# GpSimd instead of VectorE forms the low digits of column-split feed-forward tiles

**Profile.** The page is one execution under the profiler, slowest core; times in us unless marked ns, Lnnn a source line. Parts: engine busy times, 40 slices in busy tenths (PEclk is TensorE's granted clock), DMA queues, the critical chain, the costliest instruction groups (busy, mean ns, idle before and its releaser), DMA issues.

```text
span 1445.8 us, 20133 instructions
## 1 busy us (share of the span) xinstructions
PE 1414.5 (98%) x8416; PEld 1188.4 (82%) x8416; DVE 1092.6 (76%) x1326; ACT 815.7 (56%) x998; POOL 289.4 (20%) x109
## 2 busy tenths in 40 slices
PE   7999999999999999999999999999999999999997
PEld 5788888888877788888889788688888888888886
DVE  5337667989952365859999769878998857689988
ACT  4565636666445553646657356656666326277662
POOL 4598150000028695410000000000000005000000
PEclk9999999999999999999999999999999999999999
DMA  8833336555546642445756443305565453155551
GB/s 306 302 122 122 139 128 222 204 202 193 189 144 236 214 148 91 156 168 199 234 179 200 167 162 110 137 28 206 204 219 189 151 203 117 46 207 210 207 194 68
DMA packets 121227, 250.28 MB, mean 173 GB/s; under 512 B 15041, under 2 KB 27057, under 8 KB 121009
## 3 DMA queue, kind: packets, MB, share of 16 engines
q1 hardware_dynamic: 120872, 248.90, 48.9%
q10 hardware_dynamic: 264, 0.10, 0.0%
HBM read 247.94 MB, written 1.05 MB: 172 GB/s over the span
## 4 chain that ended last, share of the span: by engine, by line
PE 80%; DVE 11%; ACT 5%; issue 1%; POOL 1%; DMA 1%; DVEq 0%; ACTq 0%
PE psum L522 77%; PE psum L529 4%; DVE w_lo L1283 2%; POOL w_lo L1283 1%; DVE w_lo L1290 1%; DVE w_lo L1393 1%; DVE big L1381 1%; DVE x L1462 1%; ACT w_hi_big L1319 1%; DMA ring<-in_mlp_w 1%; DVE ring L1381 1%; ACT s_hi L1327 1%; DVE big L2962 1%; ACT w_hi_tmp L1253 1%; ACT w_hi_tmp L1263 0%
## 5 line engine op out<-in xcount | busy, mean ns | idle before, releaser
L522 PE MATMUL psum<-ht_hi,w_lo 128*128 128x256 f32 x960 | 279.7, 292 | 5.5 <-ACT work L1337 4.1
L522 PE MATMUL psum<-w_lo,ht_hi 128*128 128x512 f32 (+1 forms) x576 | 222.2, 389 | 0.8 <-DVE w_lo L1283 0.8
L522 PEld LDWEIGHTS psum<-ht_hi,w_lo 128*128 128x128 f32 x960 | 180.0, 187 | 15.5 <-issue 14.4
L522 PEld LDWEIGHTS psum<-w_lo,ht_hi 128*128 128x128 f32 x576 | 108.4, 188 | 22.1 <-DVE w_lo L1283 1.3
L522 PE MATMUL psum<-ht_lo,w_hi_tmp 128*128 128x256 f32 x448 | 125.1, 279 | 0.0
L522 PE MATMUL psum<-ht_lo,w_hi_rows 128*128 128x256 f32 x448 | 125.0, 279 | 0.0
L522 PE MATMUL psum<-ht_hi,w_hi_tmp 128*128 128x256 f32 x448 | 124.8, 279 | 0.0
L522 PE MATMUL psum<-ht_hi,w_hi_rows 128*128 128x256 f32 x448 | 124.8, 279 | 0.0
L1283 POOL TENSOR_TENSOR w_lo<-ring,w_hi_work 128x2048 fp32r<-128x2048 f32 x12 | 57.5, 4789 | 250.3 <-ACT w_hi_work L1263 250.3
L1310 ACT ACTIVATE w_hi_work<-ring 128x2048 fp32r<-128x2048 f32 x28 | 53.6, 1915 | 74.1 <-DMA ring<-in_w_ff 39.1
L522 PEld LDWEIGHTS psum<-ht_lo,w_hi_tmp 128*128 128x128 f32 x448 | 85.2, 190 | 5.8 <-issue 5.7
(11 more groups left out here) (443 smaller groups left out, 3935.4 us busy)
## 6 DMA issues: line engine op xcount, KB each, us to landing
ring<-in_w_ff SPq DMA_DIRECT2D x32, 2048.0 KB, 8.0
ring<-in_mlp_w SPq DMA_DIRECT2D x32, 2048.0 KB, 8.4
ring<-in_w_in SPq DMA_DIRECT2D x19, 2048.0 KB, 7.8
ring<-in_w_out SPq DMA_DIRECT2D x4, 2048.0 KB, 7.7
ring<-in_w_ple_gate SPq DMA_DIRECT2D x4, 2048.0 KB, 7.8
ring<-in_sb_ssm_w_in SPq DMA_DIRECT2D x4, 2048.0 KB, 8.1
ring<-in_dsa_w_in SPq DMA_DIRECT2D x3, 2048.0 KB, 8.0
ring<-in_w_up_nsa SPq DMA_DIRECT2D x2, 2048.0 KB, 8.1
```

The lines of the kernel that those rows point to most:

```text
L522: ins = pe.matmul(o, lhsT, rhs, start=start, stop=stop)
```

**Starting point.**

- median of 3 runs: 1449.52 us (1448.3 to 1464.26)
- profiled execution's span: 1445.8 us
- TensorE busy: 1414.5 us, 98%
- VectorE busy: 1092.6 us, 76%
- ScalarE busy: 815.7 us, 56%
- GpSimd busy: 289.4 us, 20%
- TensorE idle before products of the first matrix (ht_hi,w_lo): 5.5 us, 4.1 of it ended by ScalarE's L1337
- VectorE L1393, two groups of 128x2048: x28 each, 64.2 and 64.0 us
- GpSimd L1283, 128x2048 (w_hi_work): x12, 57.5 us, mean 4789 ns

**Reference program.**

```python
# first block, i = 0, 1
h = rmsnorm(x, norm_mlp[i])
x = x + jnp.square(jax.nn.relu(h @ w_ff1[i])) @ w_ff2[i]      # w_ff1: 1024 x 4096, w_ff2: 4096 x 1024
# second block, i = 0, 1
x = layer_norm(ALPHA * x + sq_relu_mlp(x, mlp_w1[i], mlp_w2[i]), ln_ffn_g[i], ln_ffn_b[i])
```

**Patch.** GpSimd makes the 48 subtractions of the column-split tiles (six tiles, two halves, four feed-forwards), in a row, each as soon as ScalarE has copied its high digits. VectorE no longer makes them. The signal that TensorE waits for is GpSimd's counter instead of VectorE's.

```diff
 POOL_SPLITS = [f"in{c}" for c in range(N_IN)] + ["out0", "out1", "dso0", "dso1"]
+POOL_SPLITS += [f"{pre}ff1.{n}" for pre in SEVEN for n in range(2, LAST + 1)]
...
-    def lower_columns(st, dve, tiles, splits, name, h):
+    def lower_columns(st, eng, tiles, splits, name, h):
 
         n, nth, c = tiles.index(name), splits.index(name), slice(h * S, (h + 1) * S)
-        dve.wait_ge(w_hi_ready.sem, st.at(w_hi_ready, 2 * nth + h + 1))
-        dve.tensor_tensor(w_lo[n % RING][:, :].rearrange("p (k n) -> p k n", k=KT)[:, :, c],
+        signal, _ = lower_digits(name, splits)
+        eng.wait_ge(w_hi_ready.sem, st.at(w_hi_ready, 2 * nth + h + 1))
+        eng.tensor_tensor(w_lo[n % RING][:, :].rearrange("p (k n) -> p k n", k=KT)[:, :, c],
                           ring[n % RING][:, :].rearrange("p (k n) -> p k n", k=KT)[:, :, c],
...
-            .then_inc(st.up(w_lo_ready), 1)
+            .then_inc(st.up(signal), 1)
+
+    def pool_mlp_seven(st, pool, pre, tiles, splits):
+
+        for n in range(2, LAST + 1):
+            for h in range(2):
+                lower_columns(st, pool, tiles, splits, f"{pre}ff1.{n}", h)
...
         for n in range(1, LAST):
-            ahead = f"{pre}ff1.{n + 1}"
-            lower_columns(st, dve, tiles, splits, ahead, 0)
-            if n == 1:
-                lower_columns(st, dve, tiles, splits, ahead, 1)
             dve_hidden_sums(st, dve, pre, n)
             dve_hidden_first(st, dve, pre, n)
-            if n > 1:
-                lower_columns(st, dve, tiles, splits, ahead, 1)
             dve_hidden_sums_low(st, dve, pre, n)
...
         for name in [f"in{c}" for c in range(9, N_IN)] + ["out0", "out1"]:
             lower_split(st, pool, TILES, SPLITS, name)
+        pool_mlp_seven(st, pool, "", TILES, SPLITS)
...
+        pool_mlp_seven(st, pool, "A.", TILES2, SPLITS2)
         pool.wait_ge(masked.sem, st.at(masked, 2))
         for name in ("dso0", "dso1"):
             lower_split(st, pool, TILES2, SPLITS2, name)
+        pool_mlp_seven(st, pool, "B.", TILES2, SPLITS2)
```

**Predicted.** TensorE bounds the feed-forwards before, VectorE plus GpSimd after: 24.8 against 21.7 us per pass, 3.1 us more, 75 us in 6 passes of 4 feed-forwards, plus some 5 us for cut chains; forecast 1528 us (1488 to 1565).

**Outcome.** Slower: a run takes 4.7% more time than it did.

The changed kernel took 1518.4 us (median of 4, 1516.2 to 1521.7) against 1449.3 us: 4.7% slower, ratio 1.0473 with a 95% interval of 1.0435 to 1.0510. It was forecast slower, at 1528 us (1488 to 1565). The profiled execution has a span of 1519.8 us, 74.0 us more than that of before.

The account below looks back on a forecast made before the run.

Parts of the forecast that it names:

- A late result of GpSimd: Rival in the follow-up runs, changed feed-forwards: the loss is GpSimd's result coming 2.3 us later than VectorE's did; no chance given.
- the sum of VectorE and GpSimd: Feed-forward pass after the change: both exclude each other reading SBUF, so 15.7 + 2 x 4.57 = 24.8 us together.
- VectorE's 15.7 us without the subtractions: Feed-forward pass: everything VectorE does between two of the column-split subtractions fills 15.7 us.
- The time that GpSimd adds: Feed-forward pass: two GpSimd subtractions, 2 x 4.57 us, shut VectorE out for their whole length; 9.1 us.
- TensorE's own pass: Feed-forwards: 22.7 us from one first-matrix tile to the next, 1.0 us of it waiting for ScalarE; 21.7 us without.
- 24 passes alike: 6 passes of 4 feed-forwards each grow by 3.1 us, 75 us in all.
- The extra for cut chains: VectorE's short links (hidden sums, high digits, low digits) are cut by a 4.6 us GpSimd instruction; some 5 us over all.
- The 4 us of idle time: TensorE's idle time at L1337, 4.1 us in the whole kernel; won if both engines worked side by side, giving 1445 us.

**Why the prediction was right.**

**The main cause.** While a GpSimd instruction reads SBUF, a VectorE instruction with two SBUF operands stands still until it ends, and in these feed-forwards all of VectorE's work in a pass is of that kind. The change took 109.7 us off VectorE and shut it out for 210.3 us: its busy time rose from 1092.6 to 1193.2 us, which is 4.4 us for each of 48 GpSimd instructions. With the same number of GpSimd subtractions added to the unchanged kernel, needed by nobody, the time rose from 1448.9 to 1581.8 us (one run); with GpSimd memsets in their place, 4.9 us long, which read nothing, it stayed at 1449.0 us. A late result of GpSimd is not the cause: TensorE has no wait for its low digits in the changed kernel.

The Trainium skill, page "SBUF — State Buffer", section "Who interferes with whom", says that a VectorE instruction with two SBUF inputs contends with a GpSimd instruction that reads SBUF, not with one that only writes it. The pair of runs with reads (+133 us) and with writes (+0.1 us) agrees.

**What bounds a pass.** The prediction took TensorE to be the limit before, with VectorE close behind, and the sum of VectorE and GpSimd to be the limit after. That held. Settled passes, the four behind the first two of a feed-forward, went from 21.4 to 24.4 us, and VectorE's timeline in such a pass has no gap but 0.34 us. Taking 2.1 us of VectorE's sums out of the pass, with all of GpSimd's work kept, brought the kernel from 1518 to 1468 us: TensorE became the limit again, and VectorE waited 3.8 us in a pass.

**The terms of the sum.** VectorE's 15.7 us without the subtractions was right. The time that GpSimd adds was put at 9.1 us and measured at 8.7, because a GpSimd instruction begins a little before the VectorE instruction it shuts out, or waits itself for one. TensorE's own pass was put at 21.7 us, from the first pass less its wait; later ones are 21.4. So 3.1 us per pass was forecast and 3.0 measured in a settled one.

The prediction then took 24 passes alike, 75 us. The 16 settled ones lost 47.4 us together, and the first two of each feed-forward 4.6 to 5.0 us together, 19.1 us in all. With the stretch up to VectorE's last block sum this is 72.8 us, of 74.0 between the two profiles and 69 between the times. That the first two passes lose nearly as much as settled ones was not worked out beforehand; here the total profited from it.

**The extra for cut chains** (some 5 us) was not needed: VectorE's row is full, and 15.7 us of its own work with 8.7 to 8.8 us of shut-outs is already the whole pass. With the GpSimd work cut into quarters, so that no wait was long, the kernel still took 1503 us in its lower runs. Without this step the forecast would have been about 1523 us, against 1518 measured. (The terms as written, 1449.5 + 75 + 5, give 1529.5 us; the forecast says 1528.)

**Won and lost.** The 4 us of idle time that VectorE's relief was to win never came. TensorE's waits for ScalarE's read of the hidden values grew from 6.6 to 54.8 us, since that read stands behind high digits of sums that VectorE now makes later.

**What it left out.** After a wait of 2.8 us TensorE was granted half its clock for about 3 us; the mean fell from 0.998 to 0.982, and TensorE was busy for 24.9 us more. This did not lengthen the changed kernel's passes: wherever the lower clock made TensorE late, VectorE would have had to wait for the hidden values, and from its first to its last block sums it did so for 0.24, 0.36, 0.56 and 0 us in the four feed-forwards (the 0.56 was there before the change). Where VectorE has more room such a fall may cost something: with one of the two halves alone on GpSimd, VectorE waited 1.2 to 2.5 us for hidden values in the second pass of each feed-forward, behind a wait of TensorE of 3.3 us and a fallen clock. How much of that is the wait and how much the clock was not separated.

**What to carry to other kernels.**

Before work goes from VectorE to GpSimd, look at where its operands lie. If both engines read SBUF with two-operand instructions, add their times and compare the sum with the engine that sets the pace: here a 2.3 us subtraction left VectorE and a 4.4 us shut-out came back. The sum counts only what meets: a GpSimd instruction that fell into a wait of VectorE cost it 0.5 us. Neighbouring rows of the profile show it without an experiment: a VectorE instruction that is longer than its like and ends just after a GpSimd instruction has been standing still, and its busy time hides that. Memsets, which only write SBUF, ran on GpSimd here at no cost to VectorE.

**What the runs showed of the hardware that was not expected.**

- GpSimd subtractions of 128x2048 with the same block as both operands took 3.8 us in the median (3.6 at least); those of the change, with two different blocks, took 4.85 (4.56 at least). The type and the layout of the output differ too, so that the operands are the reason is not shown.
- Three GpSimd memsets of 128x1792 (4.9 us with their waits) beside VectorE subtractions left those at 0.43, 0.69, 2.29 and 1.22 us.
- The recorded duration of a VectorE instruction holds the time it is shut out: 4.68 us for 0.42 us of work.
- A VectorE memset of 128x2048 float32 took 1.76 us and came 0.38 us after the instruction before it, so it replaced a subtraction of 2.28 us almost without gain. A VectorE memset of 128x1024 that ran within a GpSimd subtraction took 0.91 us, as they all did: it was not shut out.
- Not every wait of TensorE of that length was followed by a lower clock: after the one of 2.79 us that ended at 1157.07 us the granted clock stayed at 1.00 up to 1165 us; after one of 2.79 us at 314.90 us it was 0.50 from 316 us on.
